# A hybrid encoder trunk on one core: the first six granules of each expert job in places of their own, their loads issued one per lap of the ring, and down rows loaded in pairs

## The chip, the cores and the metric

The kernel runs on one core of one Trainium2 chip. The metric is the device time of one execution in microseconds (us). Three runs of the kernel before gave 1564.1, 1566.82 and 1570.39 us; their median is 1566.82.

## The reference, cut to what matters

```
for l in range(2):
    h = rmsnorm(x, norm_mix[l]); z = h @ w_in[l]            # q | k | v | fourier channels
    a = banded attention with sinks;  fo = Re(FFT2) per channel group, then a 64x64 map
    x = x + concat(rmsnorm(a), rmsnorm(fo)) @ w_out[l]
    h = rmsnorm(x, norm_ffn[l])
    if l == 0: x = x + (silu(h @ w_gate) * (h @ w_up)) @ w_down        # 1024 -> 3584 -> 1024
    else:      gates = softmax over the top 2 of 8 experts per token, 0 elsewhere
               x = x + sum over e of gates[:, e] * swiglu(h, e_gate[e], e_up[e], e_down[e])
```

There are 256 tokens of width 1024, in float32. Each of the 8 experts has three matrices of 1024 x 3584 numbers, 44 MB together, and every expert that has tokens must be read from HBM once per job.

## The kernel before, in words

All weights come in granules of 128 partitions x 2048 float32 (1 MB). A granule of a gate or up matrix is four row blocks (`k`) by 512 columns, so each partition receives four lines of 2 KB. A granule of a down matrix is two row blocks by 1024 columns, two lines of 4 KB. A dense layer or an expert job is `JOBG` = 42 granules, seven steps (`JF`) of six: two of gate, two of up and two of down.

`raw` is a ring of `RAW` = 6 places. The SP queue loads granule g into place g modulo 6 (`put`), ScalarE copies it to `whi` (the high half, `split_hi`, line 889), VectorE subtracts (`wlo`, the rest, `split_lo`, by the helper at line 1190), and TensorE multiplies with both (`mm`, line 439). `whi` and `wlo` have `SPL` = 3 places, given back by `w_used`. SP waits on two counts before it loads: `slot_free(g)` waits until granule g-6 has been split (`lo_ready`), and `used_raw(g)` until TensorE is done with granule g-6 (`w_used`), which is needed where TensorE reads `raw` itself.

The second layer's expert part is a loop over jobs whose number is found by the router at run time. A job is one expert with at most 128 tokens. A job with more than 64 tokens is wide (`swiglu`): each granule takes 12 matmuls of 512 columns. One with at most 64 is packed (`packed`): high and low halves of the tokens lie side by side, each split granule takes 8 matmuls, and the first down granule of each step (granules 6, 12, ... 36 of the job) is multiplied unsplit out of ring place 0 (`down_full`). In the tokens' tile for wide jobs (`xT`) high and low halves alternate by column. At the end of a job TensorE gathers the next job's tokens and scatters this job's result, granules 0 and 1 of the next job are split ahead (`AHEAD` = 2), and then the next job begins.

The order of the granules inside a job is gate 0, 1, up 2, 3, and then per step: gate 4, 5, down 6, 7, up 8, 9, and so on, with down 40, 41 last. The SP queue issues the loads in this same order (`ffn` and `job`): part "start" is granules 0 to 3, part "rest" the others. It runs through the end of a job into the next, always held by the same two waits. Before the first job SP issues only granules 0 to 3 of expert 0, as the number of jobs isn't known yet. After the last it loads two granules that nobody multiplies, since the code of each job splits two ahead.

Of the kernel before, what the change touches and what calls it, by code (L numbers as in the profile page):

```python
# [20 lines left out]
F32 = mybir.dt.float32  # L21
# [29 lines left out]
JOBG = 6 * JF  # L51

# [26 lines left out]
def build_trunk(nc, x, positions, norm_mix, w_in, q_norm, k_norm, sink, w_fmix, g_attn_out,  # L79
                g_fourier_out, w_out, norm_ffn, ffn_gate, ffn_up, ffn_down, w_router,  # L80
                e_gate, e_up, e_down, consts, out):
    with ExitStack() as ctx:
# [18 lines left out]
        fmixA = sb("fmixA", [P, 2, DF])  # L101
        fmixW = sb("fmixW", [P, 4, P])
        cst = sb("cst", [P, C_N])
        gain1 = sb("gain1", [P, D])
        gain2 = sb("gain2", [P, D])
        qkgain = sb("qkgain", [P, NH, HEAD])
# [32 lines left out]
        wr = posT[:].rearrange("p a b -> p (a b)")[:, 0:KD * NE].rearrange("p (k e) -> p k e", k=KD)  # L139
# [53 lines left out]
        ident = cst[:, C_ID:C_ID + P]  # L193
# [14 lines left out]
        landed = [sem(f"granule_landed{i}") for i in range(RAW)]  # L208
        hi_ready, lo_ready, w_used = sem("w_hi_ready"), sem("w_lo_ready"), sem("w_used")
# [63 lines left out]
        assert moe_base % RAW == 0 and MIXG % SPL == 0 and JOBG % RAW == 0  # L273
# [3 lines left out]
        def _(sp):  # L277
            sp.dma_start(xs[:, 0, :], x[0, 0:P, :]).then_inc(in_x, 16)
            sp.dma_start(cst[:, 0:P], consts[:, 0:P]).then_inc(in_id, 16)
# [9 lines left out]
            def put(slot, src):  # L289
                dst = raw[:, slot, :]  # L290
                if len(src.shape) == 3:
                    dst = dst.rearrange("p (k f) -> p k f", k=src.shape[1])
                sp.dma_start(dst, src).then_inc(landed[slot], 16)  # L293
# [21 lines left out]
            def ffn(part, base, slot0, wg, wu, wd, packed=False):  # L315


                def up_gran(w, j, h):
                    return w[:, 4 * h:4 * h + 4, bass.ds(j * 512, 512)]

                def down_gran(j, h):
                    return wd[:, bass.ds(j * 4 + 2 * h, 2), :]

                if part == "start":
                    for i, s in enumerate([up_gran(wg, 0, 0), up_gran(wg, 0, 1), up_gran(wu, 0, 0), up_gran(wu, 0, 1)]):
                        slot_free(base + i)
                        if packed and i == 0:
                            used_raw(base + i)
                        put((slot0 + i) % RAW, s)
                    return  # L330
                with sp.Fori(0, JF - 1) as j:
                    for c in range(6):
                        slot_free(base + 4 + j * 6 + c)
                        if packed and c == 2:
                            used_raw(base + 4 + j * 6 + c)
                        s = [up_gran(wg, j + 1, 0), up_gran(wg, j + 1, 1), down_gran(j, 0), down_gran(j, 1),
                             up_gran(wu, j + 1, 0), up_gran(wu, j + 1, 1)][c]
                        put((slot0 + 4 + c) % RAW, s)
                for h in range(2):
                    slot_free(base + JOBG - 2 + h)  # L340
                    put((slot0 + JOBG - 2 + h) % RAW, down_gran(JF - 1, h))

            mix(0)
            for part in ("start", "rest"):
                ffn(part, dense_base, dense_base, ffn_gate[0].rearrange("(k p) n -> p k n", p=P),
                    ffn_up[0].rearrange("(k p) n -> p k n", p=P), ffn_down[0].rearrange("(k p) n -> p k n", p=P))
            mix(1)

            def job(part, n, e):
                w = [w_[0].rearrange("e (k p) n -> e p k n", p=P)[bass.ds(e, 1)].rearrange("e p k n -> (e p) k n")  # L350
                     for w_ in (e_gate, e_up, e_down)]
                ffn(part, n * JOBG + moe_base, moe_base, *w, packed=True)
# [4 lines left out]
            job("start", 0, 0)  # L357
            njobs = read_jobs(sp)
            with sp.Fori(0, njobs - 1) as n:
                job("rest", n, expert_of(n))  # L360
                job("start", n + 1, expert_of(n + 1))
            job("rest", njobs - 1, expert_of(njobs - 1))

            for i in range(AHEAD):
                slot_free(njobs * JOBG + moe_base + i)
                if i == 0:
                    used_raw(njobs * JOBG + moe_base)
                put((moe_base + i) % RAW, e_gate[0, 0].rearrange("(k p) n -> p k n", p=P)[:, 0:4, 0:512])
# [8 lines left out]
        def _(pool):  # L377
            nc.gpsimd.memset(onerow, 1.0).then_inc(one_set, 1)
            nc.gpsimd.memset(eps, EPS).then_inc(eps_set, 1)
            nc.gpsimd.memset(fmixW[:], 0.0).then_inc(fmix_zero, 1)  # L380
# [17 lines left out]
            def gain(g):  # L398
                pool.dma_start(gain1[:], g.partition_broadcast(P)).then_inc(in_gain, 16)
# [37 lines left out]
        def _(pe):  # L437
# [66 lines left out]
            def mix(l):  # L504
# [28 lines left out]
                fw = fmixW[:].rearrange("p a b -> p (a b)")  # L533
# [89 lines left out]

            def act_T(f, tiles, step):

                for t in range(tiles):
                    pe.wait_ge(f.act, step * 2 + (t + 1) * (2 // tiles))
                    for b in range(4):
                        m = nc.tensor.transpose(bank[2 + t][:, b * P:(b + 1) * P], actg[:, t, b * P:(b + 1) * P], ident)  # L629
                    m.then_inc(f.T, 2 // tiles)  # L630
# [68 lines left out]
            def packed(base, lap, n7, after_gate0, before_last, y_free, tokens):  # L699
# [13 lines left out]
                def fold_T(rows_, col):  # L713

                    for b in range(4):
                        m = mm(bank[3][:, col + b * HALFP:col + (b + 1) * HALFP], rows_[:, b * P:(b + 1) * P], fold,
                               True, True)
                    m.then_inc(mo.T, 1)
# [124 lines left out]
            with pe.Fori(0, njobs) as n:  # L843
# [24 lines left out]
                with pe.Else():  # L868
                    packed(n * JOBG + moe_base, n * (JOBG // RAW) + moe_base // RAW, n * JF,
                           scatter_last, gather_next, y_free, job_split)  # L870
# [6 lines left out]
        def _(act):  # L877
# [4 lines left out]
            def split_hi(g, off, lap, count=1, granules=None):  # L882

                act.wait_ge(landed[off % RAW], (lap + 1) * 16)
# [4 lines left out]
                nc.scalar.activation(whi[:, off % SPL, :], raw[:, off % RAW, :], ACT.Copy).then_inc(hi_ready, count)  # L889
# [8 lines left out]
            def his(*gs):  # L898
                for g in gs:
                    split_hi(g, g, g // RAW)  # L900
# [122 lines left out]
            def swiglu(f, tiles, base, off0, lap0, n7, start=None, before_last=None, done=0):  # L1023


                def sp_(i, extra=0):

                    split_hi(base + i + extra * 6, off0 + i, lap0 + (off0 % RAW + i) // RAW + extra)
# [37 lines left out]
            swiglu(dn, TT, dense_base, dense_base, dense_base // RAW, 0, done=2)  # L1066
# [23 lines left out]
            def packed(base, lap0, n7, start, before_last):  # L1090

                def sp_(i, extra=0, count=1, granules=None):

                    split_hi(base + i + extra * 6, moe_base + i, lap0 + i // RAW + extra, count, granules)
# [63 lines left out]
            with act.Fori(0, njobs) as n:  # L1158
                wide = read_wide(act, n)

                def y_last():
                    act.wait_ge(w_used, n * JOBG + moe_base)
                    y_copy()

                def x_next(half):
                    x_hi(n + 1, half)

                lap0 = n * (JOBG // RAW) + moe_base // RAW
                with act.If(wide == 1):
                    swiglu(mo, 1, n * JOBG + moe_base, moe_base, lap0, n * JF,  # L1170
                           start=y_last, before_last=x_next, done=AHEAD)
                with act.Else():
                    packed(n * JOBG + moe_base, lap0, n * JF, y_last, x_next)
# [5 lines left out]
        def _(dve):  # L1179
# [12 lines left out]
            def split_lo(g, off, count=1):  # L1192

                dve.wait_ge(hi_ready, g + 1)
                tt(wlo[:, off % SPL, :], raw[:, off % RAW, :], whi[:, off % SPL, :].bitcast(F32),
# [10 lines left out]
            def los(*gs):  # L1206
                for g in gs:
                    split_lo(g, g)
# [189 lines left out]
            def swiglu(f, tiles, base, off0, n7, start=None, middle=(), before_last=None, done=0):  # L1398
                def sp_(i, extra=0):
                    split_lo(base + i + extra * 6, off0 + i)  # L1400
# [25 lines left out]
                if before_last:  # L1426
                    sp_(JOBG - 6, 1)
                    before_last(0)
                actT_lo(f, tiles, n7 + JF - 1)
                if before_last:  # L1430
                    before_last(1)
                    sp_(JOBG - 5, 1)
# [107 lines left out]
            def packed(base, n7, start, middle, before_last):  # L1540

                def sp_(i, extra=0, count=1):
                    split_lo(base + i + extra * 6, moe_base + i, count)
# [49 lines left out]
            swiglu(dn, TT, dense_base, dense_base, 0, done=2)  # L1593
# [13 lines left out]
            with dve.Fori(0, njobs) as n:  # L1607
# [21 lines left out]

                with dve.If(wide == 1):  # L1630
                    steps[0] = start_steps
                    swiglu(mo, 1, n * JOBG + moe_base, moe_base, n * JF, start=scattered,
                           middle=(lambda: way_back(sidx[:, 0:1]), next_way_in), before_last=x_next, done=AHEAD)
                    assert steps[0] == start_steps + STEPS
                with dve.Else():
                    steps[0] = start_steps
                    packed(n * JOBG + moe_base, n * JF, scattered, (lambda: way_back(sidx[:, 1:2]), next_way_in), x_next)
# [61 lines left out]
```

## Time and profile before

| | |
|---|---|
| median of 3 runs | 1566.82 us |
| the profiled execution's own time | 1564.98 us |
| its span (first to last instruction) | 1562.9 us |
| mean granted TensorE clock | 0.992 |
| TensorE busy | 1483.1 us (95%) |
| VectorE busy | 1143.2 us (73%) |
| ScalarE busy | 971.7 us (62%) |
| read from HBM | 466.94 MB |
| expert jobs, from 481 us to the end | 9 |

A busy TensorE is not TensorE at its peak, as its matmuls overlap. The share of the DMA engines is the mean over 16 of them. Times inside the execution are counted from the start of the span.

### The profile page before, as it was taken

To read this page: it belongs to the slowest core of one execution; us is meant where nothing else is said; L and a number is where in the kernel's file an instruction comes from. 1 tells how busy PE (TensorE), PEld (TensorE's weight loads), DVE (VectorE), ACT (ScalarE), POOL (GpSimd) and SP (SyncE) were. 2 spreads that over 40 slices of the span, in tenths; PEclk is the share of its full clock that TensorE was granted. 3 is DMA by queue.
4 is the path that set the end of the run, shared out by engine and by line. 5 is a ranking of instruction groups with operands and counts; after the bars stand their busy time and mean duration, and the time that the engine had idled before them with its cause. 6 is when DMAs were issued, how large, how long until landed. Compare 5 with 4: busy or idle time off the path is not lost.

```text
span 1562.9 us, 20075 instructions
## 1 busy us (share of the span) xinstructions
PE 1483.1 (95%) x6758; PEld 1150.9 (74%) x6759; DVE 1143.2 (73%) x930; ACT 971.7 (62%) x891; POOL 13.3 (1%) x26
## 2 busy tenths in 40 slices
PE   7899999999878999999999999999999999999998
PEld 5778888877766676777887887676677888666676
DVE  4764444545756778878887987877877987877877
ACT  4744333443636766766775776677676776767765
POOL 0010000000000000000000000000000000000000
PEclk9999999999979999999999999999999999999999
DMA  9376555543108999999998898999999998999997
GB/s 336 104 122 219 185 189 187 186 161 122 55 0 297 393 396 349 393 395 333 370 358 314 331 371 327 362 394 395 362 396 385 329 369 326 352 394 393 363 393 279
DMA packets 199536, 468.34 MB, mean 300 GB/s; under 512 B 7479, under 2 KB 9655, under 8 KB 199384
## 3 DMA queue, kind: packets, MB, share of 16 engines
q1 hardware_dynamic: 198384, 464.76, 80.7%
q0 software_dynamic: 1120, 3.25, 1.5%
q8 instruction: 16, 0.26, 0.1%
q14 instruction: 8, 0.07, 0.0%
q10 hardware_dynamic: 8, 0.00, 0.0%
HBM read 466.94 MB, written 1.05 MB: 299 GB/s over the span
## 4 chain that ended last, share of the span: by engine, by line
PE 61%; DVE 14%; DMA 10%; issue 7%; ACT 6%; SPq 0%; DVEq 0%; ACTq 0%
PE bank L439 60%; DVE wlo L1190 10%; DMA raw<-in_e_gate_dram 5%; ACT whi L889 5%; DMA raw<-in_e_down_dram 4%; DVE xs L1190 1%; PE bank L629 1%; DVE hT L1190 1%; DMA raw<-in_e_up_dram 1%; DMA raw<-in_w_in_dram 1%; DVE probs L1190 0%; SPq L293 0%; DVE actT L1190 0%; PE bank L462 0%; ACT hT L927 0%
## 5 line engine op out<-in xcount | busy, mean ns | idle before, releaser
L1190 DVE TENSOR_TENSOR wlo<-raw,whi 128x2048 fp32r<-128x2048 f32 (+1 forms) x405 | 919.1, 2284 | 273.1 <-ACT whi L889 270.1
L889 ACT ACTIVATE whi<-raw 128x2048 fp32r<-128x2048 f32 x403 | 766.7, 1914 | 307.0 <-PE bank L439 215.8
L439 PE MATMUL bank<-whi,hT 128*128 128x512 f32 (+1 forms) x2112 | 736.7, 400 | 45.1 <-DVE wlo L1190 32.9
L439 PE MATMUL bank<-wlo,hT 128*128 128x512 f32 (+1 forms) x1392 | 544.0, 391 | 0.0
L439 PEld LDWEIGHTS bank<-whi,hT 128*128 128x128 f32 x2112 | 400.5, 191 | 153.2 <-DVE wlo L1190 50.5
L439 PEld LDWEIGHTS bank<-wlo,hT 128*128 128x128 f32 x1392 | 265.3, 191 | 50.7 <-issue 2.1
L439 PE MATMUL bank<-whi,actT 128*128 128x512 f32 x752 | 265.4, 407 | 4.2 <-DVE actT L1190 4.0
L439 PE MATMUL bank<-wlo,actT 128*128 128x512 f32 x472 | 185.1, 392 | 0.0
L439 PEld LDWEIGHTS bank<-whi,actT 128*128 128x128 f32 x752 | 141.2, 188 | 51.7 <-DVE wlo L1190 12.3
L439 PE MATMUL bank<-raw,zs 128*128 128x512 f32 x288 | 129.4, 592 | 0.0
L439 PEld LDWEIGHTS bank<-wlo,actT 128*128 128x128 f32 x472 | 88.7, 188 | 23.1 <-issue 5.5
L439 PEld LDWEIGHTS bank<-cst,zs 128*128 128x128 f32 x704 | 93.5, 191 | 13.9 <-issue 7.7
L439 PE MATMUL bank<-cst,zs 128*128 128x64 f32 (+1 forms) x704 | 98.0, 282 | 0.0
L439 PEld LDWEIGHTS bank<-raw,zs 128*128 128x128 f32 x288 | 54.6, 190 | 54.7 <-issue 51.7
L1020 ACT ACTIVATE actT<-bank 128x512 fp32r<-128x512 f32 x35 | 20.3, 598 | 56.7 <-PE bank L629 56.7
L1033 ACT ACTIVATE probs<-bank 128x512 f32<-128x512 f32 x35 | 20.2, 598 | 42.6 <-PE bank L439 42.6
L439 PE MATMUL bank<-probs,hs 128*128 128x128 f32 x320 | 40.7, 283 | 3.7 <-DVE probs L1522 3.7
L439 PE MATMUL bank<-probs 128*128 128x512 f32 (+2 forms) x86 | 40.3, 610 | 3.7 <-DMA probs<-in_norm_mix_dram 2.3
L1190 DVE TENSOR_TENSOR zs<-bank,zs 128x256 f32<-128x256 f32 x42 | 17.8, 424 | 34.5 <-PE bank L439 34.5
L439 PEld LDWEIGHTS bank<-probs,hs 128*128 128x128 f32 x320 | 39.4, 198 | 4.5 <-DVE probs L1522 3.8
L1099 ACT ACTIVATE zs<-bank 128x512 f32<-128x512 f32 x42 | 24.7, 588 | 28.9 <-PE bank L439 28.9
L1190 DVE TENSOR_TENSOR hT<-bank,hT 128x512 fp32r<-128x512 f32 x44 | 28.6, 685 | 17.5 <-ACT hT L927 15.1
(152 smaller groups left out, 580.5 us busy)
## 6 DMA issues: line engine op xcount, KB each, us to landing
raw<-in_e_gate_dram SPq DMA_DIRECT2D x128, 1024.0 KB, 8.7
raw<-in_e_up_dram SPq DMA_DIRECT2D x126, 1024.0 KB, 9.6
raw<-in_e_down_dram SPq DMA_DIRECT2D x126, 1024.0 KB, 7.0
raw<-in_ffn_gate_dram SPq DMA_DIRECT2D x14, 1024.0 KB, 5.1
raw<-in_ffn_up_dram SPq DMA_DIRECT2D x14, 1024.0 KB, 5.0
raw<-in_ffn_down_dram SPq DMA_DIRECT2D x14, 1024.0 KB, 4.7
raw<-in_w_in_dram SPq DMA_DIRECT2D x9, 1024.0 KB, 5.3
raw<-in_w_out_dram SPq DMA_DIRECT2D x8, 1024.0 KB, 8.7
```

Of the source, the lines that this page charges most:

```text
L439: return nc.tensor.matmul(o, a, b, start=start, stop=stop)
L629: m = nc.tensor.transpose(bank[2 + t][:, b * P:(b + 1) * P], actg[:, t, b * P:(b + 1) * P], ident)
L889: nc.scalar.activation(whi[:, off % SPL, :], raw[:, off % RAW, :], ACT.Copy).then_inc(hi_ready, count)
L1020: nc.scalar.activation(actThi[:, t].rearrange("p b s -> p (b s)"), bank[2 + t][:], ACT.Copy).then_inc(f.hi, 2 // tiles)
L1033: nc.scalar.activation(actg[:, t, :], bank[t][:], ACT.Silu).then_inc(f.silu, 2 // tiles)
L1099: nc.scalar.activation(gcopy, bank[0][:], ACT.Copy).then_inc(mo.silu, 1)
L1190: return nc.vector.tensor_tensor(o, a, b, op)
```

## The change

Ring places and other buffers: five tiles of one granule each are found outside the ring, in memory whose earlier use is over when the experts begin (`near_raw`: `probsT`, `posT`, the constants but for the identity, and two parts of a new tile `side` that holds the norm gains and Fourier maps). They have semaphores of their own. Granules 0 to 4 of every job go to these five places, granule 5 to the first of them again, once granule 0 has been split. Granules 6 to 41 run through the ring of six, in six laps (`LAPS`).

The order of the loads: while the ring's laps 2 to 6 of a job are issued, one load for the following job is issued behind each lap. At the job's end come granule 5 of the next job and then its first lap (granules 6 to 11).

```
+            def job_near(n, w, i):
+                wg, wu, wd = w
+                base = n * JOBG + moe_base
+                if isinstance(n, int):
+                    if i == 0:
+                        sp.wait_ge(h_s, 20)
+                    if i == 4:
+                        sp.wait_ge(h_s, 24)
+                elif i < NSLOT:
+                    sp.wait_ge(lo_ready, base - JOBG + (i if i else NSLOT) + 1)
+                if i == NSLOT:
+                    sp.wait_ge(lo_ready, base + 1)
+                load(near_raw[i % NSLOT], up_gran((wg, wu, wg)[i // 2], i // 4, i % 2), near_landed[i % NSLOT])
+
+            def job_first(n, w):
+                wg, wu, wd = w
+                base = n * JOBG + moe_base
+                for i, s in enumerate(lap_srcs(w, 1) + [up_gran(wg, 2, 0), up_gran(wg, 2, 1)]):
+                    sp.wait_ge(lo_ready, base - RAW + i + 1)
+                    if i == 0 and not isinstance(n, int):
+                        sp.wait_ge(w_used, base - RAW + 1)
+                    put(i, s)
+
+            def job_rest(n, w, following):
+                wg, wu, wd = w
+                base = n * JOBG + moe_base
+                for L in range(2, LAPS + 1):
+                    ends = [up_gran(wg, L + 1, 0), up_gran(wg, L + 1, 1)] if L < LAPS else [
+                        down_gran(wd, JF - 1, 0), down_gran(wd, JF - 1, 1)]
+                    for i, s in enumerate(lap_srcs(w, L) + ends):
+                        slot_free(base + L * RAW + i)
+                        if i == 0:
+                            used_raw(base + L * RAW)
+                        put(i, s)
+                    if following:
+                        job_near(n + 1, following, L - 2)
...
+            for i in range(NEAR):
+                job_near(0, weights(0), i)
+            job_first(0, weights(0))
             njobs = read_jobs(sp)
             with sp.Fori(0, njobs - 1) as n:
-                job("rest", n, expert_of(n))
-                job("start", n + 1, expert_of(n + 1))
-            job("rest", njobs - 1, expert_of(njobs - 1))
+                w, following = weights(expert_of(n)), weights(expert_of(n + 1))
+                job_rest(n, w, following)
+                job_near(n + 1, following, NSLOT)
+                job_first(n + 1, following)
+            job_rest(njobs - 1, weights(expert_of(njobs - 1)), None)
```

Before the first job, SP now issues twelve granules of expert 0: granules 0 to 3 wait until the second layer's mixed norm is done (`h_s` 20), granules 4 and on until the norm before the router is done (`h_s` 24). The two loads after the last job are replaced by increments of the semaphores.

Down lines in pairs, in the dense layer and in the experts: a granule of down still covers the same 256 rows, but partition p receives the neighbouring rows 2p and 2p+1, one line of 8 KB. The activations must match, so the transposes and the packed job's folding matmuls read every second column:

```
+            def down_gran(wd, j, h):
+                return wd[:, bass.ds(j * 2 + h, 1)].rearrange("p g k n -> p (g k) n")
...
+            def down_rows(a, b):
+
+                return a.rearrange("t (h p k) -> t h k p", h=2, k=2)[:, b // 2, b % 2, :]
```

On ScalarE and VectorE only the source of a split and the semaphore that it waits on change (`granule`).

## Rows read from the trace of the kernel before

**Rows 1.** Page, 40 equal slices of the span, in tenths: granted clock and DMA share.

```profile
PEclk9999999999979999999999999999999999999999
DMA  9376555543108999999998898999999998999997
```

**Rows 2.** Windows, jobs 1 to 4: start:end, length, busy time and count by engine, clock, DMA share, GB/s.

```profile
597.28:713.82 116.54, 111.63 (x497) 81.52 (x496) 91.88 (x65) 80.78 (x69) 0.00 (x0) 1.00 1.02 380
713.82:843.27 129.45, 127.61 (x573) 104.53 (x572) 109.09 (x71) 89.54 (x60) 0.00 (x0) 1.00 0.93 340
843.27:970.84 127.57, 125.73 (x565) 102.81 (x564) 107.63 (x71) 89.48 (x60) 0.00 (x0) 1.00 0.93 343
970.84:1085.62 114.78, 109.76 (x489) 79.79 (x488) 93.35 (x66) 80.84 (x69) 0.00 (x0) 1.00 1.02 383
```

**Rows 3.** Waits, job 1 (597.3 to 713.8): total us, times, longest.

```profile
ACT whi L889 <- DMA raw<-in_e_down_dram: 7.8, 4, 2.5
```

**Rows 4.** Waits, job 2 (713.8 to 843).

```profile
ACT whi L889 <- PE bank L439: 23.5, 27, 3.4
```

**Rows 5.** DMA view, 639.13 to 686.29 (job 1): GB/s in 40 equal slices.

```profile
GB/s 384 391 387 389 386 384 387 394 413 413 400 420 380 386 386 384 387 389 387 387 387 410 410 407 417 387 389 386 389 389 387 384 386 386 401 406 403 424 396 391
```

**Rows 6.** Timeline of ScalarE, copies of granules 37; 7, 19, 25, 37, 39; 30, 36; 37.

```profile
571.33 1.91 ACT L889 ACTIVATE whi<-raw 128x2048 fp32r<-128x2048 f32 x1 [2.45 <-DMA raw<-in_e_down_dram]
...
607.66 1.91 ACT L889 ACTIVATE whi<-raw 128x2048 fp32r<-128x2048 f32 x1 [1.59 <-PE bank L439]
...
639.13 1.92 ACT L889 ACTIVATE whi<-raw 128x2048 fp32r<-128x2048 f32 x1 [2.29 <-PE bank L439]
...
654.40 1.92 ACT L889 ACTIVATE whi<-raw 128x2048 fp32r<-128x2048 f32 x1 [2.10 <-DMA raw<-in_e_down_dram]
...
686.29 1.91 ACT L889 ACTIVATE whi<-raw 128x2048 fp32r<-128x2048 f32 x1 [2.46 <-DMA raw<-in_e_down_dram]
...
691.57 1.92 ACT L889 ACTIVATE whi<-raw 128x2048 fp32r<-128x2048 f32 x1 [0.79 <-DMA raw<-in_e_up_dram]
...
791.97 1.92 ACT L889 ACTIVATE whi<-raw 128x2048 fp32r<-128x2048 f32 x1 [0.88 <-PE bank L439]
...
809.10 1.92 ACT L889 ACTIVATE whi<-raw 128x2048 fp32r<-128x2048 f32 x1 [0.88 <-PE bank L439]
...
1059.71 1.91 ACT L889 ACTIVATE whi<-raw 128x2048 fp32r<-128x2048 f32 x1 [2.46 <-DMA raw<-in_e_down_dram]
```

**Rows 7.** Loads of job 1, from issue to landing, shortest first.

```profile
DMA to landing us min/median/max: 4.8/9.5/11.7
```

**Rows 8.** Timeline of SP's queue, granules 12 and 13 of jobs 0, 1, 2, 4.

```profile
498.52 1.07 SPq L293 DMA_DIRECT2D raw<-in_e_down_dram  x2
...
614.73 1.07 SPq L293 DMA_DIRECT2D raw<-in_e_down_dram  x2
...
732.50 1.07 SPq L293 DMA_DIRECT2D raw<-in_e_down_dram  x2
...
988.25 1.07 SPq L293 DMA_DIRECT2D raw<-in_e_down_dram  x2
```

**Rows 9.** Timeline of VectorE, next jobs' granules 0 to 2 split, jobs 1 and 2.

```profile
590.51 6.69 DVE L1190 TENSOR_TENSOR wlo<-raw,whi 128x2048 fp32r<-128x2048 f32 x3
...
705.45 6.68 DVE L1190 TENSOR_TENSOR wlo<-raw,whi 128x2048 fp32r<-128x2048 f32 x3
```

**Rows 10.** Timelines of VectorE and ScalarE: second mixed norm's end, first expert granule's copy.

```profile
419.40 1.42 DVE L1239 SCALAR_TENSOR_TENSOR hs<-hs,small,gain 128x512 f32<-128x512 f32 x2
...
430.15 1.92 ACT L889 ACTIVATE whi<-raw 128x2048 fp32r<-128x2048 f32 x1 [3.09 <-PE bank L439]
```

**Rows 11.** Groups of weight loads, 713 to 843 and 140 to 340: busy, mean ns.

```profile
L439 PEld LDWEIGHTS bank<-whi,hT 128*128 128x128 f32 x225 | 43.6, 194 | 8.9 <-issue 0.2
...
L439 PEld LDWEIGHTS bank<-whi,hT 128*128 128x128 f32 x364 | 68.3, 188 | 14.1
```

**Rows 12.** Windows, the router's stretch, columns as in rows 2.

```profile
440.00:470.00 30.00, 19.15 (x101) 16.85 (x99) 17.35 (x72) 9.08 (x14) 0.00 (x0) 0.72 0.03 4
```

More of the change, by code:

```diff
@@ L51 @@
 JOBG = 6 * JF
+NEAR, NSLOT = 6, 5
+LAPS = (JOBG - NEAR) // RAW
+PAD = 256
 C_ID = 0
@@ L208, in build_trunk @@
         landed = [sem(f"granule_landed{i}") for i in range(RAW)]
+        near_landed = [sem(f"near_granule_landed{i}") for i in range(NSLOT)]
         hi_ready, lo_ready, w_used = sem("w_hi_ready"), sem("w_lo_ready"), sem("w_used")
@@ L272, in build_trunk, with ring, dense_granule, near @@
         moe_base = 2 * MIXG + JOBG
-        assert moe_base % RAW == 0 and MIXG % SPL == 0 and JOBG % RAW == 0
+        assert moe_base % RAW == 0 and NEAR % RAW == 0 and MIXG % SPL == 0 and JOBG % RAW == 0
+        def ring(off, lap):
+            return raw[:, off % RAW, :], landed[off % RAW], (lap + 1) * 16
+        def dense_granule(i, extra=0):
+            return ring(dense_base + i, (dense_base + i) // RAW + extra)
+        def near(i, n):
+            s = i % NSLOT
+            return near_raw[s], near_landed[s], ((n + 1) if s else 2 * n + 1 + i // NSLOT) * 16
+        def job_granule(n, i, extra=0):
+            if i < NEAR:
+                return near(i, n)
+            if isinstance(extra, int) and i + extra * 6 >= JOBG:
+                return near(i + extra * 6 - JOBG, n + 1)
+            return ring(moe_base + i, n * LAPS + moe_base // RAW - 1 + i // RAW + extra)
         @block.sync
@@ L313, in mix, with up_gran, ffn @@
                         sp.dma_start(cst[:, P:C_N], consts[:, P:C_N]).then_inc(in_c, 16)
[L315 to L330, printed above, removed]
+            def up_gran(w, j, h):
+                return w[:, 4 * h:4 * h + 4, bass.ds(j * 512, 512)]
+            def down_gran(wd, j, h):
+                return wd[:, bass.ds(j * 2 + h, 1)].rearrange("p g k n -> p (g k) n")
+            def ffn(base, slot0, wg, wu, wd):
+                for i, s in enumerate([up_gran(wg, 0, 0), up_gran(wg, 0, 1), up_gran(wu, 0, 0), up_gran(wu, 0, 1)]):
+                    slot_free(base + i)
+                    put((slot0 + i) % RAW, s)
                 with sp.Fori(0, JF - 1) as j:
@@ L333, in ffn @@
                         slot_free(base + 4 + j * 6 + c)
-                        if packed and c == 2:
-                            used_raw(base + 4 + j * 6 + c)
-                        s = [up_gran(wg, j + 1, 0), up_gran(wg, j + 1, 1), down_gran(j, 0), down_gran(j, 1),
+                        s = [up_gran(wg, j + 1, 0), up_gran(wg, j + 1, 1), down_gran(wd, j, 0), down_gran(wd, j, 1),
                              up_gran(wu, j + 1, 0), up_gran(wu, j + 1, 1)][c]
@@ L340, in ffn @@
                     slot_free(base + JOBG - 2 + h)
-                    put((slot0 + JOBG - 2 + h) % RAW, down_gran(JF - 1, h))
+                    put((slot0 + JOBG - 2 + h) % RAW, down_gran(wd, JF - 1, h))
             mix(0)
-            for part in ("start", "rest"):
-                ffn(part, dense_base, dense_base, ffn_gate[0].rearrange("(k p) n -> p k n", p=P),
-                    ffn_up[0].rearrange("(k p) n -> p k n", p=P), ffn_down[0].rearrange("(k p) n -> p k n", p=P))
+            ffn(dense_base, dense_base, ffn_gate[0].rearrange("(k p) n -> p k n", p=P),
+                ffn_up[0].rearrange("(k p) n -> p k n", p=P),
+                ffn_down[0].rearrange("(g p k) n -> p g k n", p=P, k=2))
@@ L347, in _, with weights @@
             mix(1)
-            def job(part, n, e):
+            def weights(e):
                 w = [w_[0].rearrange("e (k p) n -> e p k n", p=P)[bass.ds(e, 1)].rearrange("e p k n -> (e p) k n")
-                     for w_ in (e_gate, e_up, e_down)]
-                ffn(part, n * JOBG + moe_base, moe_base, *w, packed=True)
+                     for w_ in (e_gate, e_up)]
+                return w + [e_down[0].rearrange("e (g p k) n -> e p g k n", p=P, k=2)[bass.ds(e, 1)]
+                            .rearrange("e p g k n -> (e p) g k n")]
@@ L880, in _, with split_hi @@
                 act.dma_start(qkrow[:, at_:at_ + n], v[0:1, :]).then_inc(in_qkrow, 16)
-            def split_hi(g, off, lap, count=1, granules=None):
-                act.wait_ge(landed[off % RAW], (lap + 1) * 16)
+            def split_hi(g, off, granule, count=1, granules=None):
+                src, arrived, level = granule
+                act.wait_ge(arrived, level)
                 if granules is not None:
@@ L899, in his @@
                 for g in gs:
-                    split_hi(g, g, g // RAW)
+                    split_hi(g, g, ring(g, g // RAW) if g < moe_base else near(g - moe_base, 0))
             def warm_sqrt():
@@ L1021, in actT_hi, with swiglu @@
                                          ACT.Copy).then_inc(f.hi, 2 // tiles)
[L1023 removed]
+            def swiglu(f, tiles, base, off0, granule, n7, start=None, before_last=None, done=0):
                 def sp_(i, extra=0):
[L1028 removed]
+                    split_hi(base + i + extra * 6, off0 + i, granule(i, extra))
                 def silu(granules):
@@ L1088, in y_copy, with packed @@
                     copy(ysb[:, c * 512:(c + 1) * 512], bank[4 + c][:], yc_s)
-            def packed(base, lap0, n7, start, before_last):
+            def packed(base, granule, n7, start, before_last):
                 def sp_(i, extra=0, count=1, granules=None):
-                    split_hi(base + i + extra * 6, moe_base + i, lap0 + i // RAW + extra, count, granules)
+                    split_hi(base + i + extra * 6, moe_base + i, granule(i, extra), count, granules)
                 def gate_copy(j, granules):
@@ L1190, in tt, with split_lo @@
                 return nc.vector.tensor_tensor(o, a, b, op)
-            def split_lo(g, off, count=1):
+            def split_lo(g, off, granule, count=1):
                 dve.wait_ge(hi_ready, g + 1)
-                tt(wlo[:, off % SPL, :], raw[:, off % RAW, :], whi[:, off % SPL, :].bitcast(F32),
+                tt(wlo[:, off % SPL, :], granule[0], whi[:, off % SPL, :].bitcast(F32),
                    ALU.subtract).then_inc(lo_ready, count)
@@ L1207, in los @@
                 for g in gs:
-                    split_lo(g, g)
+                    split_lo(g, g, ring(g, g // RAW) if g < moe_base else near(g - moe_base, 0))
             def hT_lo(u, pieces):
@@ L1538, in x_lo, with packed @@
                    ALU.subtract).then_inc(xlo_s, 1)
-            def packed(base, n7, start, middle, before_last):
+            def packed(base, granule, n7, start, middle, before_last):
                 def sp_(i, extra=0, count=1):
-                    split_lo(base + i + extra * 6, moe_base + i, count)
+                    split_lo(base + i + extra * 6, moe_base + i, granule(i, extra), count)
                 def act_full(j):
@@ L1628, in x_next, with granule @@
                     x_lo(n + 1, half)
+                def granule(i, extra=0):
+                    return job_granule(n, i, extra)
                 with dve.If(wide == 1):
                     steps[0] = start_steps
-                    swiglu(mo, 1, n * JOBG + moe_base, moe_base, n * JF, start=scattered,
+                    swiglu(mo, 1, n * JOBG + moe_base, moe_base, granule, n * JF, start=scattered,
                            middle=(lambda: way_back(sidx[:, 0:1]), next_way_in), before_last=x_next, done=AHEAD)
@@ L1636, in _ @@
                     steps[0] = start_steps
-                    packed(n * JOBG + moe_base, n * JF, scattered, (lambda: way_back(sidx[:, 1:2]), next_way_in), x_next)
+                    packed(n * JOBG + moe_base, granule, n * JF, scattered, (lambda: way_back(sidx[:, 1:2]), next_way_in), x_next)
                     assert steps[0] == start_steps + STEPS
```

71 lines of the change are left out of this document (38 added, 33 removed).

## The prediction, made before the changed kernel was seen

> **What bounds the kernel now.** I read the forty slices first, then one window per expert job, then the waits inside one job of each kind, then the timelines of ScalarE and of the SP queue. The slices show the DMA engines near full from slice 13 on, at a full granted clock [rows 1]. Nine jobs fill that stretch. Two kinds alternate: packed jobs (at most 64 tokens) of 114.8 to 116.5 us and wide ones of 127.6 to 129.5 us [rows 2]; there are six packed (jobs 0, 1, 4, 5, 7, 8) and three wide (2, 3, 6), told by the ScalarE operation at their start. Packed jobs move 380 to 383 GB/s, wide ones 340 to 343 with TensorE busy 98 to 99% of the time [rows 2]. The waits agree: in job 1 the high-half copy of a granule waits for loads (7.8 us for down granules) [rows 3]; in job 2 it waits only for TensorE [rows 4]. So a packed job is held by the loads over most of its laps, a wide one by TensorE.
>
> **The loads' own rate.** In a stretch of job 1 in which a load is always queued, slices of gate and up loads (2 KB lines) run at 384 to 389 GB/s and slices of down loads (4 KB lines) at 400 to 424 [rows 5]. I take 387 and 413: 1.049 MB by these is 2.71 us and 2.54 us a granule. Six make 4 x 2.71 + 2 x 2.54 = 15.9 us a lap. That is what the trace has between granules 31 and 37, and the computing alone needs less: granules 19 to 25, held by TensorE at their beginning, are 15.27 us apart [rows 6]. A load issued into an idle queue lands after 4.8 us [rows 7]. With these numbers the packed job can be rebuilt: granules 12 and 13 are issued at 614.73 [rows 8], 12 lands at 619.5; the 25 granules from 13 to 37 (9 down, 16 others) take 66.2 us, so 37 lands at 685.7; its copy starts at 686.29 [rows 6]. The issue at 614.73 was late because ring place 0 is given back only when granule 6 has been used, and the loads run dry for some 3 us there.
>
> **What the change does to a job.** Per job the same 42 granules are loaded. What changes is when. Before, the ring runs on over the border of jobs: granules 0 to 5 of the next job are loaded into places 0 to 5 while granules 36 to 41 are split, when TensorE also gathers and scatters. After, granules 0 to 4 of the next job are issued one behind each of laps 2 to 6, granule 5 waits until granule 0 of that next job has been split (same place), and granules 6 to 11 stand behind granule 5 on SP's queue, though their ring places came free earlier.
>
> First consequence: laps of seven loads. From the landing of granule 12 to that of 37 there now pass 9 down granules and 16 + 4 others. Down lines double to 8 KB. No row has 8 KB lines; from 2 KB to 4 KB halving the lines' number took 0.17 us off, so halving again should take half of that, 2.455 us a granule (bounds: 2.54, no gain, and 2.37, the same gain again). The trip costs 9 x 2.455 + 20 x 2.71 = 76.3 us. With the issue of 12 unmoved (it hangs on computing, and granules 5 to 11 land in time: issued at 592.8, when granule 0 is split [rows 9], they land between 597.5 and 613.3, each four us or more ahead of its copy), granule 37 lands at 614.73 + 4.8 + 76.3 = 695.8, against 686.29: +9.5 us. Granules 38 to 40 follow at the loads' pace, as they do now, so the rest of the job shifts by 9.5.
>
> Second: the hole. Granule 41 would land near 706, next-job granule 4 near 709, and granule 0 is split (now at 707.7, after the first of the three operations in a row that begin at 705.45 [rows 9]) at 717.2. With about 2 us from issue to first data the DMA engines stand still some 10 us at each job border. Check: 28 x 2.71 + 14 x 2.455 = 110.3 us of loads, plus 10.4, plus the 3.5 near granule 12, is 124.2 us; now the same job is 114.9 from split to split. The eleven granules of lead don't survive the job: the ring holds six as before, and granule 12 is issued no earlier.
>
> A packed job after a wide one has the same distance from issue of 12 to the copy of 37 (988.25 to 1059.71) as job 1, so +9.5 for jobs 1, 4, 5 and 7. Job 0 has 72.8 us there (498.52 to 571.33) [rows 6, 8], so +8.2. Job 8 has no following job, keeps laps of six, and gains 9 x 0.085 = 0.8 by its longer lines. Packed in sum: 4 x 9.5 + 8.2 - 0.8 = +45.4.
>
> **Wide jobs.** TensorE laps are 17.13 us (granule 30 copied at 791.97, 36 at 809.10 [rows 6]); seven loads take 5 x 2.71 + 2 x 2.455 = 18.5. Granule 12 is issued at 732.50 [rows 8] and lands at 737.3. Granule 36 comes after 8 down and 16 + 4 others: 73.8 us, 811.1, 2.0 late. +2.0 for each of three: +6.0. With no gain of the lines it is 2.7.
>
> **At the edges.** Now the first four granules of job 0 are issued from 375 us on; after, they wait for the second mixed norm (VectorE from 419.40, 1.42 us), so from 420.8. The first copy is at 430.15 [rows 10], so 425.6 is early enough; if that cover went it would cost up to 5 us. The router's weights are 32 KB and are used right behind that copy; beside four granules of loads they may be late by a few us at worst, I take 0. Granules 4 to 11 fill the router's stretch, where DMA is idle. The job starts 8 granules richer, but job 0's early laps wait for computing anyway: 0. Two dummy loads go; the output stores didn't wait for them: 0.
>
> **Columns by twos.** The transposes and folds now load their weights with a column step of two. The trace has that step in wide jobs, where the job's tokens lie as interleaved halves: 194 ns a load, against 188 in the dense stage with step one [rows 11]. At 6 ns for 112 loads it is 0.7 us a packed job, behind the loads. Bounds: 0, and a doubling (another 190 ns for 28 transposes in a wide job and 56 in the dense stage: 16 + 11 us).
>
> **Sum.** Profiled execution: span 1562.9 + 45.4 + 6.0 = 1614.3, and its time 1564.98, 2.1 above its span, becomes 1616.4. The median of the runs is 1566.82, 1.8 above that execution: 1618.
>
> The Trainium skill, "DMA: Bandwidth & Descriptors", section "Why small descriptors are slow", puts a packet's overhead at about three cycles beside one cycle per 32 bytes. By it 4 KB lines are 2% faster than 2 KB ones; the trace has 6% [rows 5], so it does not agree in size. By the rule 8 KB lines would give 2.51 us instead of 2.455, and the sum would be some 3 us higher, an estimate from that page.
>
> **Rivals.**
> (a) The longer lead pays. If granules 5 to 11 didn't go dry (the hole covered by what is queued) each packed job would run at TensorE's pace: 31.5 for the first two laps and 3 x 15.27 is 77.3 between copies 7 and 37 instead of 78.6 [rows 6], and the waits near the end, of 0.8 us before copy 39 and its like, would go: some 3 us for each of six jobs, 18 in all, 1549. For it: the waits for loads are real [rows 3] and the buffers nearly double. Against: the wait of granule 5 and the order of SP's queue. It decides once the loads queued behind granule 41 last until granule 0 is split, that is 10 us, four granules; only one is queued. Chance 0.10.
> The Trainium skill, "Perfetto Trace Analysis", section "Optimization Strategy", reads a gap that keeps returning on the engine that should be full as a sign of too few buffers. By it this change would be the cure, and 1549 its time; the trace agrees that the gap returns, with 2.46 us of waiting before copy 37 [rows 6].
> (b) No change: the change's loads in the laps cost nothing because the loads have spare time. In wide jobs nearly so; in packed ones the queue is never empty after granule 12 [rows 5]. The longer lines would have to repay 9.5 us over 9 granules, over 1 us of 2.54 each. 1567, chance 0.04.
> (c) The clock falls. In the router stretch TensorE is busy two thirds of the time and the granted clock is 0.72, between its levels of 1.2 and 2.4 GHz [rows 12]. In the new laps it would have about 15 of 18.4 us. If it fell to 1.2 GHz, a lap's 15.27 us would near 30, some 11 over the load lap, five laps in five jobs: 1618 + 275. It decides once waits of 2 to 3 us between granules are enough for the clock to fall. Against: job 1 has a wait of 2.5 us in a lap already and its clock is 1.00 [rows 2, 6]. Chance 0.04.
> (d) Slower, but outside the range by mis-sized bounds: strided loads doubled (up to +27) or only half the lap effect: 0.06.
> The forecast as worked out has 0.76.
>
> **Range.** Likeliest case alone: 1604 (lines at 2.37, one job less hit, job 0 nearly free) to 1638 (lines without gain, +5; some strided cost). For eight in ten: 1600 to 1642. A difference of 0.5%, 7.8 us, is about what a measurement tells from none. Faster 0.10 (a), same 0.04 (b), slower 0.86.
>
> **What would show it.** Right: at each border after a packed job a DMA hole of some 10 us, and the issue of granule 5 at the end of granule 0's split; load laps of 18.4 us in packed jobs 0, 1, 4, 5, 7 with ScalarE waiting about 3 us more a lap for loads; job 8 unchanged; packed jobs near 125, wide near 130; down slices near 425 GB/s. Wrong: packed jobs under 117 us (then the queue isn't dry at the border), wide jobs growing as much as packed ones (a TensorE cost), or a lower granted clock.

## The result, and the profile after

The changed kernel takes 1622.03 us (median of 4 runs, 1620.88 to 1629.0) against 1565.46 us for the kernel before (4 runs, 1563.66 to 1570.39). The ratio is 1.0357, with a 95% interval of 1.0325 to 1.0388. It is slower by 3.6%, 56.6 us; 1618 had been predicted. The kernel before has executions of two kinds, near 1565 us at a mean clock of 0.991 to 0.993 and near 1572 us at 0.986 to 0.988, in changing shares (one of these 4, 8 of 19 and 7 of 13 in the sets below are of the longer kind), so ratios that differ by some 0.3% can't be told apart.

The page's slices answer to [rows 1], though each is now 40.5 us long:

```profile
PEclk9999999999979999999999999999999999999999
DMA  9275555531356979978995996997997898897995
GB/s 342 82 142 207 186 197 178 187 128 45 105 209 260 395 276 370 396 298 319 395 373 225 396 397 251 375 399 288 365 397 292 337 396 323 303 397 298 360 397 228
```

The peaks are the same as before, up to 399 GB/s. New are slices as low as 225 between them. The loads are no slower while they run; they run with holes. Windows by job, columns as in [rows 2], for jobs 1 to 4 and 8:

```profile
607.57:735.17 127.60, 115.86 (x497) 84.48 (x496) 92.05 (x65) 80.90 (x68) 0.00 (x0) 0.97 0.92 351
735.17:866.43 131.26, 128.40 (x573) 104.79 (x572) 109.27 (x71) 89.46 (x60) 0.00 (x0) 1.00 0.93 356
866.43:995.70 129.27, 126.41 (x565) 103.09 (x564) 107.88 (x71) 89.47 (x60) 0.00 (x0) 1.00 0.88 335
995.70:1120.67 124.97, 112.78 (x489) 81.36 (x488) 93.50 (x66) 80.91 (x68) 0.00 (x0) 0.99 0.87 331
...
1501.80:1619.80 118.00, 109.64 (x480) 78.83 (x478) 92.06 (x68) 78.89 (x67) 0.00 (x0) 1.00 0.85 329
```

Against [rows 2], job 1 is longer by 11.1 us and job 4 by 10.2, both packed; jobs 2 and 3, wide, by 1.8 and 1.7. Job 8, which loads nothing for a follower, ran 118.0 us, where the last 118.2 us of the kernel before did the same. Over all nine jobs: packed with a follower +10.1, +11.1, +10.2, +10.0 and +10.0, wide +1.8, +1.7 and +2.0, job 8 -0.2. That is 56.7 us, and the spans differ by 56.9. The whole loss is inside the jobs.

Where in job 1? ScalarE's timeline, the copies of granules 19, 25, 31 and 37 (before: [rows 6]):

```profile
650.84 1.92 ACT L959 ACTIVATE whi<-raw 128x2048 fp32r<-128x2048 f32 x1 [3.66 <-DMA raw<-in_e_down_dram]
...
669.36 1.91 ACT L959 ACTIVATE whi<-raw 128x2048 fp32r<-128x2048 f32 x1 [5.06 <-DMA raw<-in_e_down_dram]
...
687.88 1.91 ACT L959 ACTIVATE whi<-raw 128x2048 fp32r<-128x2048 f32 x1 [4.88 <-DMA raw<-in_e_down_dram]
...
706.36 1.91 ACT L959 ACTIVATE whi<-raw 128x2048 fp32r<-128x2048 f32 x1 [5.01 <-DMA raw<-in_e_down_dram]
```

Each lap is 18.5 us where it was 15.3 to 16. The wait for the second down granule of a lap is 5 us where it was 2.5. SP's queue in the same job, with the issues of granules 12 and 13, of the follower's granule 4, and of its granule 5 (before: [rows 8]):

```profile
624.92 0.97 SPq L318 DMA_DIRECT2D raw<-in_e_down_dram  x2
...
703.68 0.78 SPq L318 DMA_DIRECT2D side<-in_e_gate_dram  x1
...
729.23 0.38 SPq L318 DMA_DIRECT2D probsT<-in_e_gate_dram  x1
```

From the issue of granule 12 to the copy of 37 there are 81.44 us, against 71.56. Granule 12 is issued 17.35 us after the start of the job, against 17.45, so the lead at the start of the job doesn't bring it forward. Between 703.68 and 729.23 SP issues nothing. The split of the follower's granule 0 (VectorE, at 726.79) ends the pause, and the window from 720 to 731 has DMA at rest:

```profile
720.00:731.00 11.00, 9.61 (x58) 7.96 (x57) 8.38 (x7) 9.75 (x9) 0.00 (x0) 1.00 0.05 6
...
726.79 2.28 DVE L1262 TENSOR_TENSOR wlo<-probsT,whi 128x2048 fp32r<-128x2048 f32 x1
```

So both things that the prediction named are in the trace, the laps of seven loads and the hole at the border. Which of the two costs the time, the trace alone doesn't say. A border with a hole invites a fix there.

### The profile page after: what moved, and what is told of

It reads as the page before. It is cut to its first block, busy times and chain, and to the rows that moved or that the text cites. A ratio compares the mean times of both kernels' runs of the same rounds, so it can differ in the third digit from the quotient of the medians.

```text
span 1619.8 us, 20004 instructions
## 1 busy us (share of the span) xinstructions
PE 1503.2 (93%) x6758; PEld 1164.9 (72%) x6759; DVE 1144.2 (71%) x930; ACT 971.7 (60%) x891; POOL 13.3 (1%) x26
## 4 chain that ended last, share of the span: by engine, by line
PE 53%; DMA 20%; DVE 13%; issue 6%; ACT 6%; SPq 1%; DVEq 0%; ACTq 0%
PE bank L504 51%; DMA raw<-in_e_down_dram 16%; DVE wlo L1262 9%; ACT whi L959 5%; DMA raw<-in_e_gate_dram 3%; DVE xs L1262 1%; PE bank L698 1%; DVE hT L1262 1%; SPq L318 1%; DVE actT L1262 0%; DVE probs L1262 0%; PE bank L527 0%; DVE probs L1601 0%; ACT hT L997 0%; PE bank L646 0%
## 5 line engine op out<-in xcount | busy, mean ns | idle before, releaser
L1262 DVE TENSOR_TENSOR wlo<-raw,whi 128x2048 fp32r<-128x2048 f32 (+1 forms) x349 | 793.1, 2284 | 275.4 <-ACT whi L959 271.9
L959 ACT ACTIVATE whi<-raw 128x2048 fp32r<-128x2048 f32 x347 | 661.4, 1914 | 349.2 <-PE bank L504 185.4
L504 PE MATMUL bank<-wlo,actT 128*128 128x512 f32 x472 | 189.3, 401 | 0.0
L504 PEld LDWEIGHTS bank<-cst,zs 128*128 128x128 f32 x704 | 97.6, 196 | 13.6 <-issue 7.7
L504 PE MATMUL bank<-cst,zs 128*128 128x64 f32 (+1 forms) x704 | 101.6, 288 | 0.0
L1262 DVE TENSOR_TENSOR wlo<-side,whi 128x2048 fp32r<-128x2048 f32 x18 | 41.2, 2286 | 23.2 <-ACT whi L959 23.2
L1262 DVE TENSOR_TENSOR wlo<-probsT,whi 128x2048 fp32r<-128x2048 f32 x19 | 43.3, 2280 | 2.7 <-ACT whi L959 2.7
L959 ACT ACTIVATE whi<-probsT 128x2048 fp32r<-128x2048 f32 x19 | 36.3, 1910 | 11.6 <-PE bank L504 11.6
```

The costliest lines, as they stand in the source:

```text
L504: return nc.tensor.matmul(o, a, b, start=start, stop=stop)
L959: nc.scalar.activation(whi[:, off % SPL, :], src, ACT.Copy).then_inc(hi_ready, count)
L1262: return nc.vector.tensor_tensor(o, a, b, op)
```

## The experiments

Two theories. **Laps**: the loss comes from loads that stand ahead of granule 37 in the part of a packed job in which the loads are the bound; granule 12 can be issued no earlier, so nothing loaded before it helps. **Border**: the loss is the hole, made by granule 5 and by what queues behind it. Besides these, the pairs of down rows could be at fault.

The ratios below are to runs of the kernel before in the same set: 19 runs with a median of 1566.69 us for the swapped order, the laps of six and the two tests of the pairs, and 13 runs with a median of 1572.88 us for the other three kernels. They are taken over all runs and need not equal the quotient of the medians.

**Filling the border: the first lap ahead of granule 5.**

```
-                job_near(n + 1, following, NSLOT)
                 job_first(n + 1, following)
+                job_near(n + 1, following, NSLOT)
```

> At a job's border the first ring lap of the next job (granules 6 to 11) is issued ahead of its granule 5, so it no longer waits for the split of granule 0. Lap theory (the loss comes from seven loads per lap between granules 12 and 37, the hole at the border is only what is left over): the ring is full earlier, but granule 12 is issued no earlier, so the loss stays; 1615 to 1625 us, the DMA hole moves from the border to just before granule 12. Border theory (the loss is the hole of some 10 to 13 us at each border, caused by the queue behind granule 5): 1570 to 1580 us.

Measured: 1623.95 us, ratio 1.0342 (1.0309 to 1.0375). The border was filled, and it brought nothing. Windows of this kernel, first job 1, then the border behind it and the stretch that follows, and SP's issue of granule 12 in job 2:

```profile
613.79:741.69 127.90, 115.85 (x497) 84.42 (x496) 92.06 (x65) 80.90 (x68) 0.00 (x0) 0.97 0.91 346
...
733.00:745.00 12.00, 10.65 (x39) 7.17 (x39) 7.88 (x5) 7.69 (x7) 0.00 (x0) 1.00 0.92 339
745.00:762.00 17.00, 16.56 (x74) 13.47 (x73) 15.96 (x12) 11.34 (x8) 0.00 (x0) 1.00 0.05 7
...
760.39 0.96 SPq L318 DMA_DIRECT2D raw<-in_e_down_dram  x2
```

The border now moves 339 GB/s, and the DMA engines then rest for 17 us, as the ring is full and granule 12 waits for TensorE's use of granule 6. Its issue at 760.39 stands 18.7 us behind the start of job 2 (741.69), the same distance as in the kernel before (732.50 and 713.82). Job 1 is 127.9 us, against 127.6 with the hole at the border. The hole moved by one lap; the loss did not. The border theory falls.

**Laps of six: the five loads behind lap 6.**

```
                     for i, s in enumerate(lap_srcs(w, L) + ends):
                         ...
-                    if following:
-                        job_near(n + 1, following, L - 2)
+                if following:
+                    for i in range(NSLOT):
+                        job_near(n + 1, following, i)
```

> The five loads for the next job are issued behind lap 6 instead of one behind each of laps 2 to 6; granule 5 still waits for the split of granule 0. Lap theory: laps are of six again, packed jobs return to 115 to 116.5 us, wide ones to 127.5 to 129.5, and the five loads fill the border's hole; 1563 to 1570 us in all. A theory by which the places outside the ring or the wait of granule 5 cost the time: over 1600 us.

Measured: 1558.86 us (10 runs), ratio 0.9944 (0.9923 to 0.9964). It is 63 us faster than the changed kernel, and a little faster than the kernel before: nine of its ten runs (1557.61 to 1560.05 us) lie below the fastest of the 19 (1562.41). The time is some 4 us below the fast end of what the lap theory gave. In the profiled executions job 0 begins 2.7 us earlier than in the kernel before (478.32 against 481.06), and packed jobs are 0.6 to 0.8 us shorter each. Windows of its jobs 0 to 3, and of the border behind job 1, and SP's issue of granule 12 in job 1:

```profile
478.32:593.73 115.41, 110.54 (x489) 80.50 (x488) 94.14 (x66) 80.94 (x69) 0.00 (x0) 1.00 0.86 327
593.73:709.58 115.85, 111.69 (x497) 82.32 (x496) 91.87 (x65) 80.68 (x68) 0.00 (x0) 1.00 1.01 386
709.58:839.21 129.63, 127.88 (x573) 104.98 (x572) 109.10 (x71) 89.47 (x60) 0.00 (x0) 1.00 0.96 361
839.21:966.98 127.77, 126.02 (x565) 103.28 (x564) 107.70 (x71) 89.48 (x61) 0.00 (x0) 1.00 0.90 339
...
699.00:712.00 13.00, 11.62 (x44) 7.98 (x43) 8.88 (x6) 8.68 (x8) 0.00 (x0) 1.00 1.04 388
...
611.11 0.96 SPq L318 DMA_DIRECT2D raw<-in_e_down_dram  x2
```

The places, the wait of granule 5 and the pairs are all still there. Only the position of the five loads in SP's queue differs. Granule 12 is issued 17.4 us behind the start of job 1 here too, and the way from there to the copy of 37 takes 70.8 us. Packed jobs are back at 114.1 to 115.9 us, and the loads cover the border without a hole.

**A dose between: two loads in laps, three at the end.**

```
-                    if following:
+                    if following and L < 4:
                         job_near(n + 1, following, L - 2)
+                if following:
+                    for i in range(2, NSLOT):
+                        job_near(n + 1, following, i)
```

> Two of the five loads for the next job stand behind laps 2 and 3, three behind lap 6. Lap theory: the loss goes by the loads that stand ahead of granule 37, at some 2.6 us each in a packed job with a follower: two of them, less what the loads' queue had to spare, give 4 to 5 us in each of five packed jobs and nothing in wide ones; 1559 + 20 to 26, so 1577 to 1587 us. If a single load too many already cost all: near 1620 us.

Measured: 1586.89 us, ratio 1.0107 (1.0065 to 1.0148), at the upper end of what the lap theory gave. Its jobs 1 and 2:

```profile
599.90:721.11 121.21, 113.04 (x497) 82.00 (x496) 92.07 (x65) 80.77 (x68) 0.00 (x0) 1.00 0.97 369
721.11:850.76 129.65, 127.89 (x573) 104.96 (x572) 109.14 (x71) 89.47 (x61) 0.00 (x0) 1.00 0.95 360
```

Job 1 is 5.4 us longer than with none in the laps: 2.7 us for each of two loads. The wide job isn't touched.

**All five behind lap 2.**

```
-                    if following:
-                        job_near(n + 1, following, L - 2)
+                    if following and L == 2:
+                        for i in range(NSLOT):
+                            job_near(n + 1, following, i)
```

> All five loads for the next job stand behind lap 2 of the ring. Lap theory: five instead of four of them lie ahead of granule 37 (2.7 us more in each of five packed jobs), and a wide job, whose loads are only two to four us ahead at that lap, now waits some 9 us instead of 2: 1622 + 13 + 20, so 1640 to 1665 us. If only the number of loads in the last laps or the border counted: 1570 to 1625 us.

Measured: 1658.05 us, ratio 1.0571 (1.0521 to 1.0622), as the lap theory had it. Its jobs 1 and 2, and ScalarE's wait for granule 18 in job 2:

```profile
608.70:737.97 129.27, 116.06 (x497) 83.04 (x496) 92.07 (x65) 80.81 (x68) 0.00 (x0) 0.96 0.91 346
737.97:877.62 139.65, 129.61 (x573) 105.95 (x572) 109.20 (x71) 89.45 (x61) 0.00 (x0) 0.98 0.88 335
...
791.29 1.91 ACT L960 ACTIVATE whi<-raw 128x2048 fp32r<-128x2048 f32 x1 [10.21 <-DMA raw<-in_e_down_dram]
```

Packed job 1 by the number of loads ahead of granule 37: none 115.9, two 121.2, four 127.6, five 129.3 us. Four stands above the line for a reason of its own (below, at the clock). The way from the issue of granule 12 to the copy of 37 alone took 70.8, 76.2, 81.4 and 84.3 us, which is 2.7 us for each load at every dose. A wide job, whose loads have time to spare over the whole job, lost 10 us as well, since its spare time comes a little per lap and the five loads came at once.

**The pairs of down rows: taken out of the changed kernel, and alone in the kernel before.** Both exchange `down_gran`, the view of the down matrix and `down_rows`. The cut shows the exchange in the changed kernel, from pairs back to single rows; in the kernel before it was made the other way round:

```
-                return wd[:, bass.ds(j * 2 + h, 1)].rearrange("p g k n -> p (g k) n")
+                return wd[:, bass.ds(j * 4 + 2 * h, 2), :]
...
-                return a.rearrange("t (h p k) -> t h k p", h=2, k=2)[:, b // 2, b % 2, :]
+                return a[:, b * P:(b + 1) * P]
```

> As the changed kernel, but down rows as before (two lines of 4 KB a partition) and transposes and folds with column step one. Lap theory: the loss of some 57 us stays. Step-one transposes give back 2.3 us in the dense stage and a little in wide jobs; lines of 4 KB cost at most 0.05 us a down granule in packed jobs, some 0.5 us each. 1617 to 1624 us. If the paired lines or the column step were the cause: near 1567 us.

> The kernel before with down rows in pairs and column step two alone. Lap theory: within 4 us of the kernel before: +2.3 us in the dense stage from slower weight loads of the transposes (206 ns against 140), a few tenths in wide jobs, less than 1 us back in each packed job; 1564 to 1570 us. If the pairs were the cause: over 1600 us.

Measured: 1626.3 us without pairs, ratio 1.0361 (1.0329 to 1.0392), a little above what was expected; 1563.58 us with pairs alone, ratio 0.9974 (0.9956 to 0.9992), just under the range. The ratio is too near 1 to show a gain by itself, but the pairs are not the cause of the loss, and the traces show what they give in a packed job. With pairs alone job 0 has 115.50 us, against 116.2 before. In job 1 the way from the issue of granule 12 to the copy of 37, which carries ten down granules, fell from 71.56 to 70.70 us: 0.09 us a granule. The price is on TensorE, in the weight loads of the dense stage's transposes (140 to 340 us, column step two):

```profile
L635 PEld LDWEIGHTS bank<-cst,probs 128*128 128x128 f32 x50 | 7.0, 206 | 1.7 <-DVE probs L1196 1.2
```

They took 140 ns with step one. The dense stage is longer by 0.7 us for it (243.2 us between the two norms' loads of gains around it, against 242.5 without pairs), where I had expected 2.3.

**The places alone: laps of six and no pairs.** This is the edit of the laps of six and that of the pairs taken out, together.

> The five loads behind lap 6 and no pairs: down lines of 4 KB and column step one. By the runs so far: packed jobs lose again the 0.7 us that the longer lines gave (six jobs, 4 us), the dense stage gains up to 2.3 us: 1558 to 1563 us. If the gain of near_at_end over the kernel before came from the places alone, it would be at or under 1559 us.

Measured: 1561.43 us (10 runs), ratio 0.9961 (0.9938 to 0.9985). Its jobs 1 and 2:

```profile
593.45:710.02 116.57, 111.68 (x497) 81.50 (x496) 91.92 (x65) 80.79 (x68) 0.00 (x0) 1.00 1.02 384
710.02:839.50 129.48, 127.64 (x573) 104.52 (x572) 109.11 (x71) 89.50 (x60) 0.00 (x0) 1.00 0.97 361
```

Both are what the kernel before has [rows 2]: 116.54 and 129.45. So the places outside the ring, filled at the end of a job, do nothing for the jobs themselves. What this kernel gains comes ahead of the first job, which begins at 477.28 us instead of 481.06. From the issue of the router's weights to job 0's first gate copy there passed 61.6 us in the kernel before and 61.0 in the one with pairs alone, and 56.4 to 58.2 us in the seven kernels that load twelve granules ahead of the router instead of four. Which part of those loads does it wasn't tried; the clock from 470 to 482 us differed between the runs too (0.72 before, 0.86 to 0.98 in the kernels of laps of six), so the cause of these 3 to 5 us stays open. The kernel of laps of six with pairs has 0.7 to 0.8 us a packed job on top.

## Why the prediction was right, and where its steps missed

**Laps of seven loads, 9.5 us a packed job: right in mechanism, 0.6 us short.** The dose series shows it: 2.7 us for each load ahead of granule 37, the price taken from [rows 5]. Measured from the issue of granule 12 to the copy of 37: 81.44 us, predicted 81.1. The gain of the 8 KB lines had been taken as 0.085 us a granule from a halving; it measured 0.09. Packed jobs came out at +10.0 to +10.2, one at +11.1, and job 0 at +10.1 instead of +8.2.

The terms of the sum were right, and its last subtraction was not. It set a landing that it had worked out, 695.8, against a copy read from the trace, 686.29, though its own rebuilt landing of the kernel before was 685.7. Like with like, four more loads of 2.71 us less nine gains of 0.085 are 10.1 us, and that is what four of the five jobs show. Job 0 had been spared 1.3 us because its way before was longer, 72.81 us. It stayed longer afterwards, 82.97 us, so it lost 10.2 us there like the others. Why job 0 needs more isn't shown.

**The hole at the border: present, but not a cause.** Predicted some 10 us, measured 11 with 6 GB/s. The sum had it as the other side of the same 9.5 us, and that was right. But rival (a) was given the wrong point of decision: "It decides once the loads queued behind granule 41 last until granule 0 is split, that is 10 us, four granules". The swapped order did just that, and 1623.95 us was the answer, not 1549. The step that failed there is the choice of the place where the rival turns. It turns at granule 12: its issue waits for TensorE's use of granule 6, and from there to granule 37 the number of loads decides. The rival's other claim, that more lead lets packed jobs run at TensorE's pace, falls too: with the border free of holes and laps of six, job 1 is 115.85 us, still with a wait for loads in its last laps.

The rule of the Trainium skill that spoke for that rival ("Perfetto Trace Analysis", section "Optimization Strategy": a gap that keeps returning can mean too few buffers) is not borne out by adding places in this way. Eleven places instead of six, filled ahead, left job 1 at 116.57 us in the kernel with the places alone, as the gap returns where the ring of six itself is the buffer.

**Wide jobs, +2.0 each: right** (1.8, 1.7, 2.0).

**Job 8, -0.8: measured -0.2.** The term was too large by 0.6 us. The way from the issue of granule 12 to the copy of 37 shrank by only 0.3 us (71.54 to 71.25) where nine down granules were to give 0.8; why wasn't tried.

**Columns by twos, nothing: mis-sized for the transposes.** The price of 6 ns was taken from loads of the token tile [rows 11]. It held for the packed jobs' folds, whose weight loads went from 191 to 196 ns. The transposes' loads grew from 140 to 206 ns, eleven times that. It cost 0.7 us in the dense stage, well inside the bound of a doubling.

**The edges, 0: so in sum, by luck, with two parts that cancel.** The router's weights were issued at 423.02 instead of 419.46, 3.6 us later, of which the transposes explain 0.7; the rest lies in stretches with a lower granted clock (0.98 up to 112 us, 0.99 from there to 354, 1.00 in both before). The stretch from there to job 0 was 3.4 us shorter (58.2 against 61.6), so that job 0 began at 481.25 against 481.06.

**The clock, rival (c): it does fall, but for 3 to 4 us at a time.** One such place is the end of job 1, the only packed job that lost 11.1 us rather than 10.1. Window and TensorE's timeline of the changed kernel:

```profile
712.00:714.00 2.00, 2.00 (x6) 1.59 (x5) 1.56 (x2) 1.59 (x1) 0.00 (x0) 0.50 1.01 418
...
711.01 0.47 PE L504 MATMUL bank<-whi,actT 128*128 128x512 f32 x1 [2.39 <-DVE actT L1262]
...
711.55 0.40 PE L504 MATMUL bank<-whi,actT 128*128 128x512 f32 x1
...
712.89 0.63 PE L504 MATMUL bank<-whi,actT 128*128 128x512 f32 x1
```

TensorE stood still for 2.4 us before 711.01, then worked, and a microsecond later the clock was at its lower level, 1.2 GHz: the same matmul takes 0.63 us instead of 0.40. Jobs 0, 4, 5 and 7 have one such stretch each inside a lap, where the wait for loads hides it: they grew by 10.0 to 10.2 us, as the loads alone ask. Behind the last wait for loads nothing hides it. Job 1 took 28.81 us from the copy of 37 to its end, against 27.53 in the kernel before. Other kernels bear this out: with the swapped order job 1 has the same dip (a clock of 0.51 from 718 to 720) and 28.82 us, and in the changed kernel without pairs it has laps of seven but no dip behind its last lap, and 27.52 us. So the dip costs job 1 some 1.2 us.

**The sum.** 1618 was predicted and 1622.0 measured. The span grew by 5.5 us more than reckoned (56.9 against 51.4): packed jobs with a follower make 5.2 of it, job 8 0.6, the stretch ahead of the jobs 0.2, and wide ones take 0.5 back. Of the 5.2, some 4 come from the subtraction above and 1 from the dip in job 1. The miss in the median is smaller, 4.0 us, mainly because the median of the changed kernel lies only 0.5 us above its profiled execution, where 1.8 had been added.

## What to carry to other kernels

Before loads are moved, find the stretch in which the transfers are the bound, and where its first load is released. A load put inside that stretch costs its full time (here 2.7 us each), and one moved out of it gains the same. Time saved ahead of a release that computing sets is lost again. A hole in the transfers shows where they ran out of orders, not where the time was lost: fill it alone, as the swapped order did, and it moves on. Extra buffers by themselves gave the jobs nothing here (116.57 against 116.54 us); whether more places inside the bound stretch would wasn't tried. The same five places, filled from the end of the job instead of from its middle, made the difference between 3.6% slower and about half a per cent faster.

## What the runs showed of the hardware that was not expected

The length of a line still counted above 2 KB. A 1 MB load took about 2.71 us in 2 KB lines and 2.54 in 4 KB lines [rows 5], and 0.09 us less again in 8 KB lines. A column step of two left weight loads of the interleaved token tile at 194 ns but raised those of the float32 transposes from 140 to 206 ns. It raised those of the packed jobs' folds only from 191 to 196 ns. And the granted clock fell to 1.2 GHz for 3 to 4 us at a time (712.0 to 715.4 us above), behind a pause of TensorE of 2.4 us; a job with such a dip behind its last lap was 1.2 us longer than its like.
